# First loads reordered, layer 1 weights cast in HBM during layer 0, and the sample tile moved to the fourth group

**Trace summary.** The page is one execution under the profiler, slowest core; times in us unless marked ns, Lnnn a source line. Parts: engine busy times, 40 slices in busy tenths (PEclk is TensorE's granted clock), DMA queues, the critical chain, the costliest instruction groups (busy, mean ns, idle before and its releaser), DMA issues.

```text
span 3077.0 us, 52361 instructions; the slowest of 8 cores (3055.1 to 3077.0 us)
## 1 busy us (share of the span) xinstructions
PE 2822.4 (92%) x17326; PEld 1462.9 (48%) x17326; DVE 1559.5 (51%) x3239; ACT 1525.0 (50%) x3827; POOL 181.1 (6%) x318
## 2 busy tenths in 40 slices
PE   1667899999999999999996777999999999999998
PEld 0334455545455555554453333545554554545445
DVE  1334454555465555554452444555556555555544
ACT  1434554545454555554552335555555555555544
POOL 0010000000000000000000100000000000000001
PEclk9888999999999999999998888999999999999999
DMA  9598125262534234245539972243433334242437
GB/s 200 110 191 200 61 91 178 97 193 97 162 123 144 111 125 150 98 172 146 165 113 196 205 175 81 85 166 109 141 122 110 151 108 164 86 165 103 159 112 246
DMA packets 105118, 431.69 MB, mean 140 GB/s; under 512 B 18700, under 2 KB 37100, under 8 KB 67896
## 3 DMA queue, kind: packets, MB, share of 16 engines
q0 software_dynamic: 76192, 314.30, 35.9%
q1 hardware_dynamic: 28664, 114.05, 10.8%
HBM read 404.04 MB, written 74.51 MB: 156 GB/s over the span
## 4 chain that ended last, share of the span: by engine, by line
PE 84%; DMA 9%; SPq 2%; issue 2%; DVE 2%; ACT 2%; DVEq 0%; ACTq 0%; POOLq 0%; POOL 0%
PE ps_all L1036 28%; PE ps_all L1054 28%; PE ps_all L588 10%; PE ps_all L978 7%; DMA s_wup<-w_up 3%; PE ps_all L548 2%; SPq L432 2%; PE ps_all L748 2%; PE ps_all L790 2%; DMA s_wdn<-dn_bf 2%; DMA s_wdn<-w_dn 1%; DMA s_h<-meta 1%; PE ps_all L749 1%; PE ps_all L750 1%; DVE s_xhat L541 1%
## 5 line engine op out<-in xcount | busy, mean ns | idle before, releaser
L1036 PE MATMUL ps_all<-s_xn2T,s_wup 128*128 128x512 bf16 (+2 forms) x4608 | 1029.9, 370 | 52.0 <-DMA s_wup<-w_up 41.0
L1054 PE MATMUL ps_all<-s_wdn,s_aT 128*128 128x512 bf16 x4288 | 1045.3, 382 | 21.8 <-DMA s_wdn<-w_dn 9.2
L1058 DVE TENSOR_TENSOR s_h<-s_h,ps_all 128x512 f32<-128x512 f32 x1072 | 735.4, 686 | 615.0 <-PE ps_all L1054 587.2
L1036 PEld LDWEIGHTS ps_all<-s_xn2T,s_wup 128*128 128x128 bf16 x4608 | 450.4, 99 | 514.7 <-issue 74.3
L1040 ACT ACTIVATE s_relu<-ps_all 128x512 f32<-128x512 f32 (+2 forms) x576 | 324.8, 567 | 674.2 <-PE ps_all L1036 672.6
L1054 PEld LDWEIGHTS ps_all<-s_wdn,s_aT 128*128 128x128 bf16 x4288 | 402.2, 98 | 452.5 <-issue 57.9
L1041 ACT ACTIVATE s_aT<-s_relu 128x512 bf16<-128x512 f32 (+2 forms) x576 | 344.5, 602 | 34.7 <-PE ps_all L1054 5.6
L588 PE MATMUL ps_all<-s_win,s_xnT 128*128 128x512 bf16 (+1 forms) x1632 | 315.5, 350 | 8.3 <-DVE s_xnT L553 5.7
L772 ACT ACTIVATE s_P<-ps_all,s_stat 128x256 bf16<-128x256 f32 x520 | 239.8, 478 | 117.0 <-DVE s_stat L762 116.0
L978 PE MATMUL ps_all<-s_wout,s_mixT 128*128 128x512 bf16 x1072 | 250.7, 385 | 1.9 <-ACT s_mixT L825 1.2
L588 PEld LDWEIGHTS ps_all<-s_win,s_xnT 128*128 128x128 bf16 x1632 | 161.2, 99 | 162.8 <-issue 22.2
(11 more groups left out here) (122 smaller groups left out, 2089.1 us busy)
## 6 DMA issues: line engine op xcount, KB each, us to landing
s_wup<-up_bf POOLq DMA_DIRECT2D x128, 1024.0 KB, 5.5
s_wdn<-dn_bf POOLq DMA_DIRECT2D x128, 1024.0 KB, 6.4
h_mid<-s_h SPq DMA_DIRECT2D x34, 512.0 KB, 6.8
s_h<-h_mid SPq DMA_DIRECT2D x34, 512.0 KB, 7.4
s_wup<-w_up POOLq DMA_DIRECT2D x16, 1024.0 KB, 28.0
s_wdn<-w_dn POOLq DMA_DIRECT2D x16, 1024.0 KB, 29.4
s_h<-x_p SPq DMA_DIRECT2D x32, 512.0 KB, 7.7
up_bf<-s_wup SPq DMA_DIRECT2D x16, 1024.0 KB, 10.2
```

The source lines that it names most:

```text
L1036: r = e.matmul(ps_t[bk][:, 0:n], lhsT=wup_t[s][:, k, fc * 128:(fc + 1) * 128], rhs=x2[:, k, 0:n], start=(k == 0), stop=(k == 7))
L1054: r = e.matmul(ps_t[db][:], lhsT=aT[:, fc, j * 128:(j + 1) * 128], rhs=wdn_t[s][:, fc, hf * 512:(hf + 1) * 512], start=(fc == 0), stop=(fc ...
L1058: dve(lambda e, hf=hf, db=db: e.tensor_tensor(out=h_t[hs][:, hf * 512:(hf + 1) * 512], in0=h_t[hs][:, hf * 512:(hf + 1) * 512], in1=ps_t[d ...
```

**Old kernel.**

- time, median of 3 runs: 3076.51 us (3076.12 to 3078.6)
- the profiled execution: its time, and span of its slowest core: 3078.81 us, 3077.0 us
- TensorE busy: 2822.4 us (92%)
- VectorE busy / ScalarE busy: 1559.5 us / 1525.0 us
- DMA, over the span: 431.69 MB, mean 140 GB/s
- longest waits of TensorE: 89.7 us for the normalised tile (line 548), 41.0 us for cast loads of `w_up`, 21.0 us at the pool matmul (line 718)

**Reference program.**

```python
for l in range(DEPTH):                      # DEPTH = 2, D_MODEL = 1024, D_FF = 4096
    q, k, v, u = _project(h, ln1[l], w_in[l])            # rmsnorm, then 1024 x 1280
    q, k = _rope(q, pos), _rope(k, pos)
    a = attention(q, k, v, attn_sinks[l])   # window 128, 8 heads, 2 key heads, a learned sink per head
    pm = _pool_mix(u, pos, n, pool_w[l], pool_scale[l])  # causal means over 2/4/8/16 rows, four 128 x 128 weights
    h = h + concatenate([a, pm]) @ w_out[l]
    h = h + _mlp(h, ln2[l], w_up[l], w_down[l])          # relu(x @ w_up)**2 @ w_down
y = _rmsnorm(h, ln_f)
```

**Change tried.**

- The first loads are put in order: the meta tile, the identity, the first prompt tile and the first norm's weights go first, and masks, pool matrices and small constants wait for the first transposes of TensorE. The next x tiles of the start wait for earlier transposes, and the last norm's weights for the fifth group.
- In layer 0 the first group loads cast pieces and stores nothing; the second group loads them cast again and stores the bf16 copy; from the third group on the copy is loaded.
- From the third group of layer 0 on, after every second piece, one DMA casts a piece of layer 1 (or `w_in`, `w_out`) from HBM to HBM, 18 in all. Layer 1 then loads only bf16 copies of these.
- The sample tile goes from the second to the fourth group in both layers. Its two key heads are stepped side by side, with scores, transposes and values of a head in one PSUM bank (two banks, before three for each head in turn), and its cache loads have two buffers.
- The relu scratch of the MLP has one buffer, before two. The scheduler's model has a DMA rate for each queue.

```diff
 MACROS = [
-    [[0, 1], [33, 2, 3, 4]] + [list(range(a, a + 4)) for a in range(5, 33, 4)],
-    [[1, 2, 3], [33, 4, 5, 6]] + [list(range(a, a + 4)) for a in range(7, 31, 4)] + [[31, 32]],
+    [[0, 1], [2, 3, 4, 5], [6, 7, 8, 9], [10, 33, 11, 12]] + [list(range(a, a + 4)) for a in range(13, 33, 4)],
+    [[1, 2, 3], [4, 5, 6, 7], [8, 9, 10, 11], [12, 33, 13, 14]] + [list(range(a, a + 4)) for a in range(15, 31, 4)] + [[31, 32]],
 ]
...
-DMA_BW = 300e3
+DMA_BW = {"pool": 330e3, "sp": 200e3, "act": 200e3}
...
+    win_d = dt_tmp("win_bf", [128, 8 * 1280], BF16)
+    wout_d = dt_tmp("wout_bf", [128, 8 * D], BF16)
...
-    r_t, r_b = sbn("relu", 2, [128, 512])
+    r_t, r_b = sbn("relu", 1, [128, 512])
...
-    kc_t, kc_b = sb("kc", [128, 4, 128], BF16)
-    vc_t, vc_b = sb("vc", [128, 4, 128], BF16)
+    kc_t, kc_b = sbn("kc", 2, [128, 4, 128], BF16)
+    vc_t, vc_b = sbn("vc", 2, [128, 4, 128], BF16)
...
+    first_pe = []
+    preloaded = set()
+
     def load_x(l, ti, hs):
+        early = [first_pe[-2]] if l == 0 and 2 <= len(first_pe) < 8 else []
         if l == 1:
             dma("sp", h_t[hs][:], hs_d[ti], reads=[hs_db[ti]], writes=[h_b[hs]], sembuf=h_b[hs])
         elif ti == 0:
@@ -463,14 +471,45 @@
             dma("sp", h_t[hs][:], x_s, writes=[h_b[hs]], sembuf=h_b[hs])
         else:
             seq, r = divmod(ti - 1, 16)
-            dma("sp", h_t[hs][:], x_p[seq, r * 128:(r + 1) * 128, :], writes=[h_b[hs]], sembuf=h_b[hs])
+            dma("sp", h_t[hs][:], x_p[seq, r * 128:(r + 1) * 128, :], writes=[h_b[hs]], sembuf=h_b[hs], after=early)
 
     def load_att_weights(l):
-        for gi in range(2):
-            dma("sp", g_t[gi][:], gbc[l, gi], writes=[g_b[gi]], sembuf=g_b[gi])
-        dma("pool", win_t[:], w_in[l].rearrange("(k p) n -> p k n", p=128), writes=[win_b], sembuf=win_b)
-        dma("pool", pw_t[:], pool_w[l].rearrange("g c e -> c g e"), writes=[pw_b], sembuf=pw_b)
-        dma("pool", wout_t[:], w_out[l].rearrange("(k p) n -> p k n", p=128), writes=[wout_b], sembuf=wout_b)
+        dma("sp", g_t[0][:], gbc[l, 0], writes=[g_b[0]], sembuf=g_b[0])
+        if l == 0:
+            dma("pool", win_t[:], w_in[l].rearrange("(k p) n -> p k n", p=128), writes=[win_b], sembuf=win_b)
+            dma("pool", pw_t[:], pool_w[l].rearrange("g c e -> c g e"), writes=[pw_b], sembuf=pw_b)
+            dma("pool", wout_t[:], w_out[l].rearrange("(k p) n -> p k n", p=128), writes=[wout_b], sembuf=wout_b)
+        else:
+            dma("pool", win_t[:].rearrange("p k n -> p (k n)"), win_d, reads=[win_db], writes=[win_b], sembuf=win_b)
+            dma("pool", pw_t[:], pool_w[l].rearrange("g c e -> c g e"), writes=[pw_b], sembuf=pw_b)
+            dma("pool", wout_t[:].rearrange("p k n -> p (k n)"), wout_d, reads=[wout_db], writes=[wout_b], sembuf=wout_b)
+
+        if l:
+            dma("sp", g_t[1][:], gbc[l, 1], writes=[g_b[1]], sembuf=g_b[1])
+
+    def up_src(l, p):
+        return w_up[l][:, p * 512:(p + 1) * 512].rearrange("(k p) n -> p k n", p=128)
+
+    def dn_src(l, p):
+        return w_dn[l][p * 512:(p + 1) * 512, :].rearrange("(c p) n -> p c n", p=128)
+
+    converts = [(win_d.rearrange("p (k n) -> p k n", k=8), w_in[1].rearrange("(k p) n -> p k n", p=128), win_db),
+                (wout_d.rearrange("p (k n) -> p k n", k=8), w_out[1].rearrange("(k p) n -> p k n", p=128), wout_db)]
+    for p_ in range(NPIECE):
+        converts.append((up_d[1, p_].rearrange("p (k n) -> p k n", k=8), up_src(1, p_), up_db[1][p_]))
+        converts.append((dn_d[1, p_].rearrange("p (c n) -> p c n", c=4), dn_src(1, p_), dn_db[1][p_]))
+    n_cvt = [0]
+
+    def convert_next():
+        i = n_cvt[0]
+        if i >= len(converts):
+            return
+        n_cvt[0] += 1
+        last = len(S.ops) - 1
+        while S.ops[last].eng != "pe":
+            last -= 1
+        out, in_, db = converts[i]
+        dma("pool", out, in_, writes=[db, cvt_b[i % 2]], sembuf=cvt_b[i % 2], after=[last])
 
...
-        if m == 0:
-            dma("pool", wup_t[s][:], w_up[l][:, p * 512:(p + 1) * 512].rearrange("(k p) n -> p k n", p=128),
-                writes=[wup_b[s]], sembuf=wup_b[s])
-            dma("sp", up_d[l, p], flat, reads=[wup_b[s]], writes=[up_db[l][p]], sembuf=wst_b[0][s])
+        if l == 0 and m < 2:
+            dma("pool", wup_t[s][:], up_src(l, p), writes=[wup_b[s]], sembuf=wup_b[s])
+            if m == 1:
+                dma("sp", up_d[l, p], flat, reads=[wup_b[s]], writes=[up_db[l][p]], sembuf=wst_b[0][s])
         else:
             dma("pool", flat, up_d[l, p], reads=[up_db[l][p]], writes=[wup_b[s]], sembuf=wup_b[s])
 
@@ -495,10 +534,10 @@
         l, m = SEQ_M[q]
         s = gp % 2
         flat = wdn_t[s][:].rearrange("p k n -> p (k n)")
-        if m == 0:
-            dma("pool", wdn_t[s][:], w_dn[l][p * 512:(p + 1) * 512, :].rearrange("(c p) n -> p c n", p=128),
-                writes=[wdn_b[s]], sembuf=wdn_b[s])
-            dma("sp", dn_d[l, p], flat, reads=[wdn_b[s]], writes=[dn_db[l][p]], sembuf=wst_b[1][s])
+        if l == 0 and m < 2:
+            dma("pool", wdn_t[s][:], dn_src(l, p), writes=[wdn_b[s]], sembuf=wdn_b[s])
+            if m == 1:
+                dma("sp", dn_d[l, p], flat, reads=[wdn_b[s]], writes=[dn_db[l][p]], sembuf=wst_b[1][s])
         else:
             dma("pool", flat, dn_d[l, p], reads=[dn_db[l][p]], writes=[wdn_b[s]], sembuf=wdn_b[s])
...
+        t_op = pe(tr, [xhb, ident_b], [ps_b[bank]], cost=0.45)
+        if gi == 0:
+            first_pe.append(t_op)
...
+    def sample_attention(l, par, qT, qTb, kT_own, kT_own_b, vu_own, vu_own_b, kcT_t, kcT_b, mix, mixb):
+        P, PT, asb = P_t[par], PT_t[par], a_t[par]
+        chains = [[None] * 2 for _ in range(4)]
+        own = []
+        for T in range(2):
+            for g in range(2):
+                c = dict(P=Buf("sP%d%d" % (T, g)), PT=Buf("sPT%d%d" % (T, g)), a=Buf("sa%d%d" % (T, g)), st=Buf("sst%d%d" % (T, g)),
+                         st2=Buf("sstb%d%d" % (T, g)), st3=Buf("sstc%d%d" % (T, g)), i=4 * par + 2 * T + g)
+                lend(P_bg[par][0], c["P"])
+                lend(PT_bg[par][0], c["PT"])
+                lend(a_bg[par][T], c["a"])
+                for k in ("st", "st2", "st3"):
+                    c[k].writers = sorted({x for b in stat_bufs(c["i"]) for x in b.writers + b.readers + b.gen_base})
+                    c[k].gen_base = list(c[k].writers)
...
+        def step(T, bk, vc, vcb):
+            G = range(2)
+            ch = chains[T]
+            sT = [st_t[ch[g]["i"]] for g in G]
+            sc = [sinkc_t[:, l * 2 + g:l * 2 + g + 1] for g in G]
+            sv = [ps_t[bk[g]][:, 0:256] for g in G]
+            pv = [ps_t[bk[g]][:, 256:320] for g in G]
+            ptps = [ps_t[bk[g]][:, 320:448].bitcast(BF16) for g in G]
+            aTs = [ps_t[bk[g]][:, 448:512].bitcast(BF16) for g in G]
+            pb = [ps_b[bk[g]] for g in G]
+            slot = [(T % 2) * 2 + g for g in G]
+            acol = [(T % 2) * 256 + g * 64 for g in G]
+            for g in G:
+                def sscores(e, g=g, T=T, bank=bk[g]):
+                    r = None
+                    for j_ in range(4):
+                        s_ = 4 * T + j_
+                        lt = qT[:].rearrange("p h t -> p (h t)")[:, (g * 16 + s_) * 32:(g * 16 + s_ + 1) * 32]
+                        e.matmul(ps_t[bank][32 * j_:32 * j_ + 32, 0:128], lhsT=lt, rhs=kcT_t[:, j_, g, :], start=True, stop=True,
+                                 tile_position=(0, 32 * j_))
+                        r = e.matmul(ps_t[bank][32 * j_:32 * j_ + 32, 128:256], lhsT=lt, rhs=kT_own[:, g, :], start=True, stop=True,
+                                     tile_position=(0, 32 * j_))
+                    return r
+                pe(sscores, [qTb, kcT_b, kT_own_b], [pb[g]], cost=0.5)
...
+            for g in G:
+                def sptr(e, g=g):
+                    e.transpose(out=ptps[g][:, 0:128], in_=P[:, slot[g], 0:128], identity=ident_t[:])
+                    return e.transpose(out=ptps[g][:, 128:256], in_=P[:, slot[g], 128:256], identity=ident_t[:])
+                pe(sptr, [ch[g]["P"], ident_b], [pb[g]], cost=0.2)
+            for g in G:
+                act(lambda e, g=g: e.activation(out=PT[:, slot[g], :, :].rearrange("p f t -> p (f t)"), in_=ptps[g], func=AF.Copy), [pb[g]], [ch[g]["PT"]], cost=0.39)
+            for g in G:
+                def spv(e, g=g, vc=vc, bank=bk[g]):
+                    r = None
+                    for j_ in range(4):
+                        dst = ps_t[bank][32 * j_:32 * j_ + 32, 256:320]
+                        e.matmul(dst, lhsT=PT[:, slot[g], 0, 32 * j_:32 * j_ + 32], rhs=vc[:, j_, g * 64:(g + 1) * 64], start=True, stop=False,
+                                 tile_position=(0, 32 * j_))
+                        r = e.matmul(dst, lhsT=PT[:, slot[g], 1, 32 * j_:32 * j_ + 32], rhs=vu_own[:, g * 64:(g + 1) * 64], start=False, stop=True,
+                                     tile_position=(0, 32 * j_))
```

(142 more changed lines are left out.)

92 lines of the change are left out of this document (removed).

**Outcome.** Faster: a run takes 3.9% less time than it did.

The changed kernel took 2958.0 us (median; 2952.8 to 2959.9) against 3076.5 us: a ratio of 0.961, interval 0.959 to 0.963. The prediction said 2946 us, range 2900 to 2995. The profiled execution took 2952.77 us; the spans of its cores go from 2921.3 to 2951.2 us (core 3).

A forecast was written before the change was run, and what follows sets the result against it. TensorE was taken to bound the kernel, with losses at the start and layer boundary: 3076.5 - 80 (boundary) - 76 (start) + 15 (sample tile's chain) + 10 (casts sharing the weight queue), about 2946 us; range 2900 to 2995.

The forecast's parts named there:

- the start: Layer 0's first two groups: half the 57.8 us first-tile wait, ending near 410 us instead of 490; gain 75 to 80 us.
- the boundary: Layer 1's first group: casts moved to a stretch with DMA 39% busy; 15 of 97 us lost stay, gain 80 us.
- the sample tile's serial chain: Attention of the sample tile, both layers: no longer hidden in a DMA stall, it runs in full groups; cost 15 us.
- all 97 us lost there: From 1650 to 1900 us, TensorE's 179.6 us busy at clock 0.85 are worth 153 us, so 97 us are lost.
- Its prices: DMA queues in the first 330 us: 6.9 us a MB on the cast queue, 2.9 on the other with the stores.
- The casts in HBM: The 18 casts for layer 1 share the queue of the weight loads; cost 10 us.
- The strongest way to a slower kernel: Weight loads behind each of 18 casts (31.2 us against 21) come 10 us late, 180 in all: 3100 us; slower 0.05.

**Why the prediction was right in its number and wrong in its account.**

Times by stage are read from the store of one group's last tile to that of the next; they are core 7's unless the median of the eight cores is named. The two cores of each pair (0 and 1, 2 and 3, and so on) end 13 to 51 us apart in the changed kernel, and core 7 is the earlier of its pair there and the later one before, so for the start the median is the better measure.

**The number.** 2946 us was forecast, 2958.0 us measured: 118 us gained against 131. That the sum came out is luck. On the median core the start (groups 1 and 2 of layer 0) gained 104 us where 76 were forecast, the boundary (group 1 of layer 1) 87 us where 80 were, the group behind it 10 us where nothing was, and groups 3 and 4 of the two layers, which now hold the sample tile, lost 72 us where 15 were forecast.

**The cause of the gain.** Five parts of the change were each put back alone into the changed kernel. In the kernel's time, the old sample steps cost 44 us, the sample tile back in the second group 26 us, layer 1's casts back in its first group 23 us, the old order of the first loads 15 us, the stores back in the first group 9 us. Together that is 117 of the 118 us, but that they add up so well is partly luck: the median span of all cores, over every execution used, fell by 128 us (3062 to 2934), and there the five cost 51, 34, 36, 27 and 16 us, 164 in all. Either way the largest part is the sample tile with its two items (70 us of the time), which the prediction had booked as a loss of 15 us. The single relu buffer and the scheduler's DMA rates were not put back alone. The 10 us of layer 1's second group (175.6 us before, 165.7 us after) came back with none of the five; they may be theirs, or due to two parts together.

**The step that failed** was that the sample tile's serial chain had been hidden in the DMA-bound first groups and would come out once moved. It had not been hidden. Layer 1's first group took 236 us before; 184 us with the casts but without the sample tile; 180 us with the sample tile (new steps) but without casts; 148 us with neither. 36 and 32 us add, and the old steps can make up the other 20, since they cost 22.0 us in groups 3 and 4 of that layer; no run had the casts and the tile back together. Moved to the fourth group, the tile takes its cost along: groups 3 and 4 went from 327.5 to 364.7 us in layer 0 and from 321.7 to 358.1 us in layer 1. Moving it back shifted 41 and 36 us the other way. So the move itself pays nothing in these stages; what it brings (26 us) falls in later ones and was not traced to a cause. What surely pays is the new form of the steps: the old form in the new place cost 28.6 and 22.0 us more in just these two stages.

**The layer boundary, forecast as a gain of 80 us.** The size came out, the cause only in part. The prediction put all 97 us lost there down to casts and stores, since the DMA engines were 76% busy. With the casts put back alone the stage took 36 us more on core 7, 39 us on the median core, and the kernel 23 us. A high DMA share is no proof that every wait in a stage is for DMA; the sample tile was in the same stage.

**The start, forecast as a gain of 76 us.** The prediction took groups 1 and 2 as bound by the sum of their DMA time, and had them end near 410 us; on the median core they ended at 390.6 us. Its prices held: on core 3 the cast queue took 73.5% of 330 us for 34.39 MB, or 7.1 us a MB (6.9 forecast), the other queue 2.9 us a MB, and on core 7 the DMA engines were busy 95% of 377 us, or 358 us (335 to 375 forecast). But the sum alone doesn't set the end. With the old order of the first loads the same loads and stores took 28 us longer; with the stores in the first group, and so fewer casts, 19 us longer (DMA engines busy 71% of 417 us on core 7); with the sample tile back, 33 us. These are medians; they make 80 of the 104 us gained, and no run shows the rest. The wait for the first tile went from 57.8 us to 17.5 us, so that every core starts some 40 us earlier, and 28 of these are left at the end of the second group. The 33 us of the sample tile are paid back in groups 3 and 4, which took 37 us more than before.

In the kernel's time the order and the stores are worth only 15 and 9 us, in the median span 27 and 16 us. The time is that of the slowest core, and in the changed kernel that is a late one of its pair with a wait of its own. From 430 to 600 us the chain that ended last on core 3 has these pieces (start, length, what):

```profile
441.82 0.40 ACT s_dbf L807
...
464.10 0.42 SPq L436
464.56 1.46 DMA nvs<-s_dbf
466.10 0.61 ACT s_dbf L907
...
570.51 9.60 DMA h_mid<-s_h
580.17 11.51 DMA s_h<-x_p
```

The last two lines are a tile's load that waits for the store which empties its slot; TensorE then waits 13.5 us for that tile. On the other seven cores this wait is 2.3 to 5.9 us. TensorE's waits on core 3, total, times and longest, at the pool matmul and for this tile:

```profile
PE ps_all L912 <- ACT s_dbf L907: 38.5, 4, 14.8
PE ps_all L1134 <- DVE s_xn2T L594: 16.8, 5, 13.5
```

**What the sample tile still costs** is in the first lines of the chain: at 441.8 us the tile's keys and values are staged for output, 48 small output DMAs follow one another on the issuing queue until 465.0 us, and only then may the pool matrices' result be written, because it shares the staging buffer. TensorE stands still for 14.4 us. With the result written to another buffer the kernel took 2904.8 us, 53 us less. The wait had been in the profile before, and the prediction did not use it:

```profile
PE ps_all L718 <- ACT s_dbf L713: 21.0, 6, 11.3
```

The Trainium skill's page "DMA: Bandwidth & Descriptors", section "Anatomy of one DMA", gives a fixed cost of about 2 us to a DMA issued from GpSimd. These come from SyncE, for which that section gives none; here the last of the train lands 1.46 us after its issue, which is of that order, but the wait is made by the issues, about 0.46 us apart, not by the landing.

**The casts in HBM, forecast as a cost of 10 us.** Confirmed as small: groups 3 to 9 of layer 0 took 1182.8 us with them and 1177.8 us without on the median core, 1176.5 and 1183.0 us on core 7, 1196.1 and 1187.6 us on core 3. The strongest way to a slower kernel, weight loads held up 10 us behind each cast, did not come. That is not because casts landed fast: the median was 12.0 us for `w_up` and 17.2 us for `w_dn`, but the three `w_dn` casts between 377 and 771 us on core 7 took 32.9 us, as long as the 31.2 us of that forecast. TensorE all the same waited for no weight piece in that stretch, and for copied `w_up` pieces 4.7 us in the whole span of core 7:

```profile
PE ps_all L1134 <- DMA s_wup<-up_bf: 4.7, 4, 2.0
```

That forecast's 21 us of TensorE work for a piece was also a little high: it divided by 134, but the kernel loads 144 pieces (128 copies and 16 casts of `w_up`), which makes it 19.6 us.

**What to carry to other kernels.**

When a stage is short of work and its DMA engines are busy, list everything else that stands in that stage before giving the whole loss to DMA; here two causes in one stage, 36 and 32 us, added. Ask of a long chain what it costs in a full stage and in an empty one, and test by moving it: if the cost moves along unchanged, shorten the chain or free its buffers instead of finding it a place. Look through the waits for a buffer that two uses share when one of them ends in many small output DMAs. And before a stage is priced on one core, see how the cores differ: core 7 gave 40 and 45 us for two causes that cost 19 and 28 us on the median core, because it ran early in one kernel and late in the others.

**What the runs showed of the hardware.**

- Small output DMAs of 4 KB left the issuing queue about 0.46 us apart on core 3, so 32 of them held their source buffer for over 14 us, though the last one landed 1.46 us after its issue.
- Casts from HBM to HBM of a 1 MB bf16 piece landed in 12.0 us (rows of 512 columns) and 17.2 us (rows of 1024) in the median of core 3, and in 32.9 us for three `w_dn` pieces in a full stretch on core 7. With all 18 of them, layer 0's groups 3-9 took 1182.8 us on the median core, 1177.8 us without.
- The eight cores run the same instructions in the same order and still ended 30 us apart (2921.3 to 2951.2 us). In every pair of cores (0 and 1, 2 and 3, 4 and 5, 6 and 7), in all three executions of the changed kernel used here, one core ended 13 to 51 us before the other; of cores 0 and 1, and of 4 and 5, it was not the same one each time. The cause is open.
